# Sample attention of a decoder step: both halves of a request's columns in one stationary tile

### Which function is being tuned?

```python
NREQ, REQT, HEADS, HD, NMEM = 8, 4, 4, 64, 256        # requests, tokens, heads, head width, memory rows

def mixer_x(q, k, v):
    bsz, t, _ = q.shape
    qh = q.reshape(bsz, t, X_HEADS, X_HEAD_DIM).astype(jnp.float32)
    s = jnp.einsum('bthd,bmhd->bhtm', qh, k.astype(jnp.float32)) * (X_HEAD_DIM ** -0.5)
    p = jax.nn.softmax(s, axis=-1)
    o = jnp.einsum('bhtm,bmhd->bthd', p, v.astype(jnp.float32))
    return o.reshape(bsz, t, D_X).astype(q.dtype)

# in mixing_sublayer, for the sample group
x_out = mixer_x(q, cache_mem_k[l], cache_mem_v[l])
```

### What was edited?

The lower part of a request's 16 columns now goes into the same stationary tile as the upper part, 64 columns further on. One tile holds four requests' places, upper parts in columns 0 to 63 and lower parts in 64 to 127, and each group of four requests (one chunk) writes a 256-column half of the bank. A product against `whi` and one against `wlo` (`mm2`) replace the triple, which adds the lower-by-lower term. The two row halves of a bank are then added: ScalarE copies the rows that have to change partitions (`cross`), VectorE adds them to the rest (`sum_halves`). The softmax's division moves ahead, from the copy of the result to the probabilities. The second tile of each pair is no longer zeroed for this use.

```diff
--- before.py
+++ after.py
@@ -157,6 +157,7 @@
         mem = stage[:, :, :].rearrange("p a b -> p (a b)")[:, 0:2 * D].rearrange("p (t d) -> p t d", t=2)
         hM = [z[:, 0:KD * NMEM].rearrange("p (k m) -> p k m", k=KD) for z in qs]
         b_rows = xn[:, :, DA:DA + DB]
+        crossed = sq[:, :, :].rearrange("p a b -> p (a b)")[:, 0:NMEM]
         vg, ug = stage[:, 0:3, :], stage[:, 3:6, :]
         xg = stage[:, :, :].rearrange("p a b -> p (a b)").rearrange("p (k t) -> p k t", k=KD)
         prob = xn[:, :, :].rearrange("p a b -> p (a b)")[:, 0:8 * NMEM].rearrange("p (g m) -> p g m", g=8)
@@ -270,7 +271,7 @@
             "logit_out", "exp2_out", "pos_in", "pos_done", "rounds_ok", "pos_moved", "sel_out",
             "selT_done", "selT_out", "gat_done", "gat_hi", "gat_lo", "esilu", "eh_out", "eT_done", "eT_hi_out", "eT_out",
             "y_hi_out", "y_out", "y_last_out", "scat_done", "x_added", "fin_out",
-            "to_row_out", "from_row_out", "got_added", "zero_set", "left_hi", "left_lo", "xn_blank", "xg_out", "xm_blank", "xm_turned", "ticked", "settled")}
+            "to_row_out", "from_row_out", "got_added", "zero_set", "crossed_in", "sP_out", "left_hi", "left_lo", "xn_blank", "xg_out", "xm_blank", "xm_turned", "ticked", "settled")}
         zero_filled, x_spread, rows_in, y_saved, got_in = (
             sem(n) for n in ("zero_filled", "x_spread", "rows_in", "y_saved", "got_in"))
         stored, final_stored = sem("stored"), sem("final_stored")
@@ -324,6 +325,10 @@
             nc.tensor.matmul(out, a_hi, b_lo, start=False, stop=False, **kw)
             return nc.tensor.matmul(out, a_lo, b_hi, start=False, stop=stop, **kw)
 
+        def mm2(out, both, b_hi, b_lo, start, stop):
+            nc.tensor.matmul(out, both, b_hi, start=start, stop=False)
+            return nc.tensor.matmul(out, both, b_lo, start=False, stop=stop)
+
         def blk(ring, slot, b, n=1):
 
             return ring[:, slot % SPL, b * P:(b + n) * P]
@@ -334,8 +339,13 @@
 
             return z.rearrange("p (f b c) -> p f b c", f=2, c=DIAG)[:, :, :, 0:HEADS * REQT]
 
+        def low_columns(z):
+
+            return z.rearrange("p (f b c) -> p f b c", f=2, c=DIAG)[:, :, :, P // 2:P // 2 + HEADS * REQT]
+
         def only(z, f, r):
-            return z[:, f * NREQ * DIAG + r * P:f * NREQ * DIAG + (r + 1) * P]
+            at = (f * NREQ + r // 4 * 4) * DIAG + r % 4 * P
+            return z[:, at:at + P]
 
         def rstd_event(l, e):
 
@@ -428,7 +438,7 @@
                 for k in range(KD):
                     if u == 1 and k == KD - 1:
                         pool.wait_ge(chunk_used, C_DOWN + DOWN_CH - 1)
-                        zero_pair(qs)
+                        zero_pair(qs[0:1])
                     pool.wait_ge(sq_out, KD * u + k + 1)
                     if k:
                         nc.gpsimd.tensor_tensor(ssum[:, 0:NT], ssum[:, 0:NT], sq[:, k % 2, :], ALU.add)\
@@ -477,7 +487,7 @@
                 store(io["pool_sample"][l, :, 0:PBUF - REQT, :],
                       io["state"][l].rearrange("(b r) d -> b r d", r=PBUF)[:, REQT:PBUF, :])
                 pool.wait_ge(chunk_used, C_LAYER[l] + 10)
-                zero_pair(sPT)
+                zero_pair(sPT[0:1])
                 pool.wait_ge(S["v_out"], l + 1)
                 store(io["v_rows"][l], vg[0:NS, 2, :])
                 power(square_event(l, E_A), N_A, DA)
@@ -575,6 +585,12 @@
                 if k > 2:
                     act.wait_ge(ssum_out, (KD - 1) * u + k - 2)
                 nc.scalar.activation(sq[:, k % 2, :] if k else ssum[:, 0:NT], xT[:, k, :], ACT.Square).then_inc(sq_out, 1)
+
+            def cross(b):
+
+                nc.scalar.activation(crossed[0:P // 2, :], bank[b][P // 2:P, 0:NMEM], ACT.Copy)
+                nc.scalar.activation(crossed[P // 2:P, :], bank[b][0:P // 2, NMEM:2 * NMEM], ACT.Copy)\
+                    .then_inc(S["crossed_in"], 1)
 
             def keep_kv(l):
                 act.wait_ge(rstd_ok, 1)
@@ -620,10 +636,12 @@
                                                     ACT.Exp, bias=nmx[:, g:g + 1], accum_out=den[:, g:g + 1])
                     last.then_inc(S["exp_done"], 1)
                 hi_static(act, c0 + 6)
+                act.wait_ge(chunk_used, c0 + 5)
+                cross(3)
+                hi_static(act, c0 + 7)
                 act.wait_ge(S["smax_out"], l + 1)
-                nc.scalar.activation(sP[:, :], bank[3][:, 0:NMEM], ACT.Exp, bias=nmx[:, 8:9],
+                nc.scalar.activation(sP[:, :], sP[:, :], ACT.Exp, bias=nmx[:, 8:9],
                                      accum_out=den[:, 8:9]).then_inc(S["sexp_done"], 1)
-                hi_static(act, c0 + 7)
                 for t in range(3):
                     act.wait_ge(S["v_done"], 3 * l + t + 1)
                     act.wait_ge(rstd_ok, rstd_event(l, E_MIX))
@@ -652,8 +670,7 @@
                     sum_squares(b_rows, N_B, (t,), signal=t == 2)
                 turn_hi(l, (0, 1))
                 act.wait_ge(chunk_used, c0 + 12)
-                nc.scalar.activation(os_rows[:, :], bank[6][:, 0:DX], ACT.Copy, scale=rden[:, 8:9])\
-                    .then_inc(S["os_rows_out"], 1)
+                cross(6)
                 hi_static(act, c0 + 13)
                 turn_hi(l, (2, 3))
                 act.wait_ge(S["os_done"], l + 1)
@@ -910,6 +927,12 @@
 
                 dve.wait_ge(rB_done, n_th)
                 V.tensor_copy(rB[:, :], bank[b][:, 0:NT]).then_inc(rB_out, 1)
+
+            def sum_halves(to, b, n):
+
+                dve.wait_ge(S["crossed_in"], n)
+                V.tensor_tensor(to[0:P // 2, :], crossed[0:P // 2, :], bank[b][0:P // 2, 0:NMEM], ALU.add)
+                return V.tensor_tensor(to[P // 2:P, :], crossed[P // 2:P, :], bank[b][P // 2:P, NMEM:2 * NMEM], ALU.add)
 
             for b in range(4):
                 dve.wait_ge(mem_turned, b + 1)
@@ -955,9 +978,9 @@
                     V.scalar_tensor_tensor(out=qT[:, f, :], in0=bank[4 + f][:, 0:NT], scalar=HD ** -0.5,
                                            in1=rB[:, :], op0=ALU.mult, op1=ALU.mult).then_inc(S["q_out"], 1)
 
-                def own(q_, f, p):
+                def own(columns, f, p):
                     h = 2 * f + p
-                    return own_columns(q_)[HD * p:HD * p + HD, f, :, h * REQT:(h + 1) * REQT]
+                    return columns(qs[0])[HD * p:HD * p + HD, f, :, h * REQT:(h + 1) * REQT]
 
                 def sample_q(f, p):
                     return qT[HD * p:HD * p + HD, f, SEQ:NT].rearrange("p (b t) -> p b t", t=REQT)
@@ -965,10 +988,11 @@
                 dve.wait_ge(S["q_out"], 2 * l + 2)
                 dve.wait_ge(zeroed, 2 * l + 1)
                 for f, p in halves:
-                    last = V.tensor_copy(own(qs[0], f, p), sample_q(f, p))
+                    last = V.tensor_copy(own(own_columns, f, p), sample_q(f, p))
                 link(last)
                 for f, p in halves:
-                    last = V.tensor_tensor(own(qs[1], f, p), sample_q(f, p), own(qs[0], f, p).bitcast(F), ALU.subtract)
+                    last = V.tensor_tensor(own(low_columns, f, p), sample_q(f, p), own(own_columns, f, p).bitcast(F),
+                                           ALU.subtract)
                 last.then_inc(S["qs_out"], 1)
                 lo_static(dve, c0 + 4)
                 for n, i in enumerate((2, 3, 0, 1)):
@@ -979,12 +1003,13 @@
                     if n == 1:
                         lo_static(dve, c0 + 5)
                 lo_static(dve, c0 + 6)
-                dve.wait_ge(chunk_used, c0 + 5)
-                link(V.reduce_max(mx[:, 8:9], bank[3][:, 0:NMEM], AX.X))
+                link(sum_halves(sP, 3, 2 * l + 1))
+                link(V.reduce_max(mx[:, 8:9], sP[:, :], AX.X))
                 V.tensor_scalar(nmx[:, 8:9], mx[:, 8:9], -1.0, None, ALU.mult).then_inc(S["smax_out"], 1)
                 lo_static(dve, c0 + 7)
                 dve.wait_ge(S["sexp_done"], l + 1)
                 link(V.reciprocal(rden[:, :], den[:, :]))
+                V.tensor_scalar(sP[:, :], sP[:, :], rden[:, 8:9], None, ALU.mult).then_inc(S["sP_out"], 1)
                 lo_static(dve, c0 + 8, c0 + 9)
                 for t in range(3):
                     dve.wait_ge(S["xb_done"], 3 * l + t + 1)
@@ -1007,7 +1032,7 @@
                 dve.wait_ge(zeroed, 2 * l + 2)
                 turned_p = bank[5][:, 0:256].rearrange("p (f b c) -> p f b c", f=2, b=NREQ)
                 link(V.tensor_copy(own_columns(sPT[0]), turned_p))
-                V.tensor_tensor(own_columns(sPT[1]), turned_p, own_columns(sPT[0]).bitcast(F), ALU.subtract)\
+                V.tensor_tensor(low_columns(sPT[0]), turned_p, own_columns(sPT[0]).bitcast(F), ALU.subtract)\
                     .then_inc(S["sPT_out"], 1)
                 dve.wait_ge(S["o_done"], 4 * l + 4)
                 for t in range(2):
@@ -1038,6 +1063,7 @@
                         .then_inc(S["b_out"], 1)
```

(14 more changed lines are left out.)

### Where does the old version spend its time?

The page is one execution under the profiler, slowest core; times in us unless marked ns, Lnnn a source line. Parts: engine busy times, 40 slices in busy tenths (PEclk is TensorE's granted clock), DMA queues, the critical chain, the costliest instruction groups (busy, mean ns, idle before and its releaser), DMA issues.

```text
span 1478.0 us, 21653 instructions
## 1 busy us (share of the span) xinstructions
PE 1443.4 (98%) x7678; PEld 1230.3 (83%) x7678; DVE 1175.3 (80%) x1110; ACT 954.9 (65%) x923; POOL 112.4 (8%) x132
## 2 busy tenths in 40 slices
PE   7999999999999999999999999999999999999996
PEld 5889999999888888888888888888888887888774
DVE  6556766744647788988888888898898889899997
ACT  7635433344446777777777777777777777777774
POOL 1212211002212100000000000000000000001021
PEclk9999999999999999999999999999999999999998
DMA  9633687655522999999999999999999999999991
GB/s 372 238 120 144 223 279 268 240 176 192 177 91 86 335 370 365 362 403 370 353 397 367 363 386 370 368 368 380 370 351 397 370 358 385 353 379 367 387 392 77
DMA packets 67281, 456.31 MB, mean 309 GB/s; under 512 B 7636, under 2 KB 7930, under 8 KB 15639
## 3 DMA queue, kind: packets, MB, share of 16 engines
q1 hardware_dynamic: 59543, 427.91, 76.2%
q0 software_dynamic: 5680, 20.49, 3.5%
q10 hardware_dynamic: 2016, 7.34, 1.3%
HBM read 434.10 MB, written 21.88 MB: 309 GB/s over the span
## 4 chain that ended last, share of the span: by engine, by line
PE 92%; ACT 3%; DVE 3%; issue 1%; POOL 0%; DMA 0%; POOLq 0%; SPq 0%; DVEq 0%; ACTq 0%
PE bank L323 29%; PE bank L325 28%; PE bank L324 28%; PE bank L1834 2%; ACT whi L307 1%; DVE wlo L311 1%; ACT junk L539 1%; DVE x L1244 1%; PE bank L1595 0%; PE bank L1812 0%; PE bank L1642 0%; PE bank L1766 0%; PE bank L1805 0%; PE bank L1652 0%; PE bank L1423 0%
## 5 line engine op out<-in xcount | busy, mean ns | idle before, releaser
L311 DVE TENSOR_TENSOR wlo<-raw,whi 128x2048 fp32r<-128x2048 f32 x400 | 916.4, 2292 | 166.4 <-ACT whi L307 165.1
L307 ACT ACTIVATE whi<-raw 128x2048 fp32r<-128x2048 f32 x400 | 765.3, 1915 | 148.3 <-PE bank L325 147.6
L323 PE MATMUL bank<-whi,gT_hi 128*128 128x512 f32 x896 | 363.5, 406 | 1.5 <-DVE gT_lo L1249 1.5
L325 PE MATMUL bank<-whi,gT_lo 128*128 128x512 f32 x896 | 354.3, 395 | 0.0
L324 PE MATMUL bank<-wlo,gT_hi 128*128 128x512 f32 x896 | 352.9, 394 | 0.0
L325 PEld LDWEIGHTS bank<-whi,gT_lo 128*128 128x128 f32 x896 | 168.4, 188 | 39.4
L323 PEld LDWEIGHTS bank<-whi,gT_hi 128*128 128x128 f32 x896 | 169.2, 189 | 35.5 <-issue 1.7
L324 PEld LDWEIGHTS bank<-wlo,gT_hi 128*128 128x128 f32 x896 | 169.3, 189 | 34.6
L323 PE MATMUL bank<-whi,eT_hi 128*128 128x512 f32 x448 | 177.3, 396 | 1.0 <-DVE eT_lo L1264 1.0
L324 PE MATMUL bank<-wlo,eT_hi 128*128 128x512 f32 x448 | 177.0, 395 | 0.0
L325 PE MATMUL bank<-whi,eT_lo 128*128 128x512 f32 x448 | 176.2, 393 | 0.0
(11 more groups left out here) (251 smaller groups left out, 1457.0 us busy)
## 6 DMA issues: line engine op xcount, KB each, us to landing
raw<-in_stream SPq DMA_DIRECT2D x402, 1024.0 KB, 6.3
x_slots<-zero POOLq DMA_DIRECT2D x18, 640.0 KB, 6.0
rows_e<-x_slots ACTq DMA_DIRECT2D x7, 512.0 KB, 5.6
y_slots<-y_rows ACTq DMA_DIRECT2D x7, 512.0 KB, 6.3
const<-in_const SPq DMA_DIRECT2D x1, 1192.0 KB, 21.4
stage<-in_mem SPq DMA_DIRECT2D x2, 512.0 KB, 3.8
xn<-in_x_prompt SPq DMA_DIRECT2D x1, 1024.0 KB, 11.3
out_y_prompt<-xm SPq DMA_DIRECT2D x2, 512.0 KB, 2.7
```

The source lines that it names most:

```text
L307: nc.scalar.activation(whi[:, slot % SPL, :], raw[:, slot, :], ACT.Copy).then_inc(hi_ready, 1)
L311: nc.vector.tensor_tensor(wlo[:, slot % SPL, :], raw[:, slot, :], whi[:, slot % SPL, :].bitcast(F), ALU.subtract).then_inc(lo_ready, 1)
L323: nc.tensor.matmul(out, a_hi, b_hi, start=start, stop=False, **kw)
L325: return nc.tensor.matmul(out, a_lo, b_hi, start=False, stop=stop, **kw)
```

### How fast was the old version?

| | |
|---|---|
| time, median of 3 runs | 1480.21 us (1480.15 to 1482.88) |
| the profiled execution's own time | 1480.59 us |
| its span in the profile | 1478.0 us |
| granted TensorE clock over the span | 0.997 |
| PE (matmul) busy | 1443.4 us, 98% |
| VectorE (DVE) busy | 1175.3 us, 80% |
| ScalarE (ACT) busy | 954.9 us, 65% |
| GpSimd (POOL) busy | 112.4 us, 8% |
| chain that ended last | PE 92%, of it L323 29%, L325 28%, L324 28% of the span |

### What was expected?

TensorE, busy 98% of the span, was taken to bound the kernel. Value stage 3.8 us, score stage nothing, less 0.4 us for copies and adds, made 3.4 us: 1476.8 us, range 1474.8 to 1478.8.

### Did it help?

The kernel needs nearly the same time, 0.18% less.

| | before | changed |
|---|---|---|
| time, median of 19 runs each | 1481.82 us | 1478.85 us |
| lowest and highest | 1479.97 to 1482.88 us | 1477.20 to 1480.60 us |
| ratio to before | | 0.9982 (95% interval 0.9975 to 0.9988) |
| profiled execution, its span | 1480.59, 1478.0 us | 1478.16, 1476.0 us |
| PE busy, instructions | 1443.4 us, 7678 | 1437.9 us, 7614 |

A forecast was written before the change was run, and what follows sets the result against it.

The forecast's parts named there:

- the level that the gain was taken from: Time of the kernel before, 1480.21 us, from which the forecast took 3.4 us to reach 1476.8 us.
- The value stage gave what was forecast, 1.9 us per layer: Value stage: sixteen fewer products per layer, one each 118 ns, counted in full as 3.8 us for two layers.
- The deduction of 0.4 us for the copies and adds ahead of the fold: Value stage: four added pieces make the chain 1.1 us longer, just in time, and delay row scaling; 0.2 us off per layer.
- The score stage gained nothing, as forecast: Score stage: 16 fewer products per layer would be worth 1.9 us, but VectorE's `wlo` sets what follows; counted as nothing.
- TensorE will only wait longer: Score stage: VectorE's list up to `wlo` is unchanged, so removed products only lengthen TensorE's idle time; no gain counted.
- The rival that was named: Ahead of the fold: copies and adds hold up transposes 1 us per layer, giving 1478.4 us; chance 0.34 for within 0.2%.

### Why was the prediction wrong?

The forecast was 1476.8 us within 1474.8 to 1478.8; measured were 1478.85 us, 0.05 us outside, and a gain of some 3.0 us where 3.4 were forecast. The gain comes from the value products (the probabilities times the cached values), which gave 3.8 us; the score products gave nothing. The 0.8 us between 3.8 and the measured 3.0 are a remainder. TensorE's clock, which falls behind the longer wait in the score stage in some executions, is the likely cause of it, but this is argued and not shown.

**The step that failed is the level that the gain was taken from.** The forecast took its gain off 1480.21 us, the median of three executions of the kernel before. Nineteen executions have a median of 1481.82 us, and 21 and 26 more have 1481.31 and 1482.36 us. This is 1.6 of the 2.05 us by which the time missed; 1481.82 less 3.4 would have been 1478.4, inside the range. Two traces of the kernel before show what three executions can hide: one took 1480.59 us, with the clock at 1.00 through the start of the experts, the other 1482.38 us, with half clock there for 3.4 us and rows gathered 1.1 us later. Whether this is what spreads the times in general is left open.

**The value stage gave what was forecast, 1.9 us per layer.** Two groups of 24 products became two of 16, each 1.89 instead of 2.84 us long. The fold behind them (the first products of TensorE that use the sample rows) started 1.96 us earlier in layer 0, 0.07 us of which had been there before the stage. With only the value stage changed the kernel kept the whole gain (ratio 0.9970, 0.9959 to 0.9981).

**The deduction of 0.4 us for the copies and adds ahead of the fold was not needed.** At 0.38, 0.38, 0.41 and 0.42 us they end at 118.95, 0.34 us before the fold starts at 119.29, as early as it would have without them. The scaling of rows behind them starts 0.30 us ahead of the fold instead of 1.49, and nothing waited for that.

**The score stage gained nothing, as forecast, but the step "TensorE will only wait longer" left the clock out.** VectorE's remainder of the next chunk ends at 56.80 us instead of 56.88, and the projection starts right behind it in both kernels; with only the score stage changed the kernel took as long as before (ratio 0.9999, 0.9990 to 1.0008). Waiting longer is not always free, though. Behind 1.9 us of idle time in layer 1 the granted clock fell from 1.00 to 0.50 (2.4 to 1.2 GHz) for 3.4 us in two of three traces that have this wait, and the projection took 53.93 instead of 52.37 us, 1.56 us longer. In four traces of kernels that wait 0.4 to 0.7 us there (the kernel before twice, the wait filled, the score stage put back) it did not fall. That the wait can bring it down shows best where it was made longer: with half of the score products left out, TensorE waited 2.6 and 3.0 us (and 1.1 and 1.2 us inside the stage), the clock fell behind both score stages, the two projections took 1.6 and 2.4 us more, and the 3.8 us of the value stage were gone (ratio 1.0004, 0.9995 to 1.0013). All 11 executions of that kernel had a mean clock of 0.990 to 0.993; 57 of the kernel before had 0.994 to 0.998.

What the fall takes from an execution of the changed kernel is not settled. With the wait filled by 14 products that nobody reads, which delay nothing, the kernel took 0.8 us less than the changed one on the mean, with the score stage put back 1.0 us less; these differences are no larger than their uncertainty. With only the score stage changed the traced clock fell as well, but over 11 executions the kernel took 0.1 us less than the kernel before on the mean. One thing that may hide the cost is a later fall ahead of the experts, behind a wait of 2.6 us for gathered rows. It came in the traces with the wait filled, with the score stage put back and in the second one of the kernel before, where the clock had not fallen behind the score stage, and in neither of the two traces where it had fallen there behind 1.9 us. So the one fall may stand in place of the other; no run separates them.

The two levels of the clock are what the Trainium skill describes in "TensorE: Matmul & The Clock Gate", section "What's actually happening": the gate follows how busy TensorE has been, and how many products run at half clock when a kernel starts differs from run to run. The traces agree: the records of the clock have only 1.00 and 0.50, and of the first products of 512 columns, from 12 us on, those up to 15.5 us in one trace of the kernel before and up to 18.2 us in one of the changed kernel start 0.43 us apart, the next ones 0.23. The Trainium skill's section "HAM oscillation — how this bites in real kernels" on the same page describes products that start at half clock behind a wait for a DMA. The traces agree in part: here TensorE waited for VectorE, and behind 1.9 us the first products still ran at full clock, which fell 1.0 to 1.5 us later.

**The rival that was named, a delay of the transposes behind the fold by 1 us per layer, did not happen**: they started 1.97 us earlier (119.85 instead of 121.82 us). That its 1478.4 us lie nearer to the measured time than the forecast does is chance.

### What carries over to other kernels?

Before counting products taken out of a stage, find what starts the work behind it: here one row, VectorE's remainder ending 0.05 us before the next weight load in the kernel before, told that half of the removed products were worth nothing. Then ask what the freed time turns into, since a TensorE that waits a microsecond or two longer can fall to half clock, which lengthened the work behind the wait by 1.6 to 2.4 us each time here; such a stage may be better left as it was, or the work that it waits for moved ahead, which was not tried. And where the gain in sight is 0.2%, take the level from more than three executions, since single ones of the kernel before lay some 4 us apart (1479.96 to 1484.04).

### What did the runs show of the hardware?

The granted clock fell behind a wait of 1.9 us in one execution and not in the next of the same kernel, and behind waits of 2.6 and 3.0 us in the one execution that was traced; each of these falls lasted 3.4 us, or 6.8 in layer 1 of the last. Those of 3.4 us began 0.8 to 1.5 us after the products had begun again (at 376.56 for products from 375.02 on); the one of 6.8 us began while TensorE still waited. Ahead of the experts, behind 2.6 us, it fell in four of the seven traces with that wait. At half clock products of 384 columns started 0.32 us apart instead of 0.17.
